# A hybrid attention block on 8 cores: branch-output slices loaded and split head by head, gating out of PSUM, tanh for sigmoid, VectorE and GpSimd interleaved by waits

## The chip, the cores and the metric

One Trainium2 chip, 8 cores. Each core computes 128 of the 1024 rows of the output and everything that these rows need. The metric is the device time in microseconds of the slowest core; the lower the better.

## The reference

One residual layer over x (1 x 1024 x 1024, float32), cut to what matters:

```python
h = rms_norm(x, pre_norm_g)
qa, ka, va, ga, cq, ckv, kr, gb, gm = split(h @ w_in)
oa = swa_sink_attention(qa, ka, va, a_sinks)          # branch A: window of 128, 8 heads of 64
ya = (oa * silu(ga)) @ a_w_o
q  = rms_norm(cq, g) @ b_w_uq                         # branch B: 8 heads, 64 + 32 rotary
kn, vb = rms_norm(ckv, g) @ b_w_ukv
ob = chunk_causal_block_attention(q, [kn, rope(kr)], vb)
yb = (ob * silu(gb)) @ b_w_o
g  = sigmoid(gm)                                      # two gates of 1024 columns each
out = (g[0] * ya + g[1] * yb) @ w_out
x  = x + rms_norm(out, post_norm_g)
```

## The kernel before

All arithmetic is at float32 accuracy by splitting: every factor is written as a high part (`_h`, made by a ScalarE copy into the rounded type fp32r) and a low part (`_l`, the float32 value minus the high part, made by VectorE or GpSimd), and each product is three matmuls (`product`, lines 1058 to 1060: high by high, low by high, high by low), here of 128 x 128 by up to 512 columns.

Weights come from HBM in slices of 128 x 1024 float32 (512 KB), in the order of the list SLICES, by DMAs that SyncE (SP) issues one after the other; each waits until its place in a ring of raw buffers is free. `split_hi(n)` is ScalarE's high half of slice n (line 476), `split_lo(n)` the low half, on VectorE (line 751) or, for the slices named in POOL_LO, on GpSimd (line 390). The low half overwrites the raw slice. Four slices of the branch outputs (OWN_SLOT: w_bo 1, w_ao 2, w_ao 3, w_bo 3) have places of their own, which lie over the keys, so that their loads wait until the scores of all heads are done (b_s).

The program is five instruction streams written out by hand, with semaphores between them; nothing is reordered. Stages, by the time in the profiled core: the latents of all 1024 rows and the projections of the own rows (to 60 us), branch A's attention, values and keys of branch B (to 100), a loop over the 8 heads of branch B (100 to 147), and the tail (to the end).

In the loop, for head h: scores in two PSUM banks (banks 0 and 1 for even heads, 2 and 3 for odd ones), `b_max` (VectorE, line 941), `b_exps` (ScalarE, 669), the turn of the probabilities by TensorE in two halves (`turn_probs`, line 1063), their high half (`probs_hi`, 686) and low half (`probs_lo`, 936), and `values` (line 1315, banks 6 and 7 by pairs of heads). Between them TensorE does `filler` slices: the 16 slices of the merge gates w_gm (`merge_gates`, four to a block of 512 columns, bank 5), whose result `gm_copy` (662) takes out of PSUM after each block, then w_ao 0 and w_ao 1. `values_sum` (950, 953) adds the four parts of a pair's values into u_b.

The tail: `rden_b` is the reciprocal of the softmax denominators; VectorE multiplies gb by it (1019, 1021), TensorE turns gb (bank 3), ScalarE copies it to gT_b (709). `gated(half)` multiplies u_b by gT_b and splits the result into ub_h and ub_l, all in SBUF on VectorE (960, 962, 964). `branch_out` multiplies the gated branches with w_ao and w_bo into banks 0 to 3, half hf of the columns to bank b0 + hf. ScalarE applies the sigmoid to gm (715 to 720) after loading that table (483). `merge_a` and `merge_b` (970, 976, 978) form mrg; TensorE turns it (`merged_T`, banks 4 and 5), `merged_hi` and `merged_lo` (678, 983) split it into mT_h and mT_l, and `output` multiplies with the eight slices of w_out. Last, the row norm (728 to 732), the scaling and the residual (1046 to 1051), and the stores.

Of the kernel before, what the change touches and what calls it, by code (L numbers as in the profile page):

```python
# [95 lines left out]
POOL_LO = [SLOT["w_gb", 0], SLOT["w_gb", 3], SLOT["w_uv", 0]] + [SLOT["w_gm", _i] for _i in (*range(6), *range(7, 4 * NGM, 2))]  # L96
POOL_LO += [SLOT["w_bo", 0], SLOT["w_bo", 2], SLOT["w_bo", 1], SLOT["w_ao", 3], SLOT["w_out", 0], SLOT["w_out", 2]]


# [1414 lines left out]
```

## Time and profile before

| | us |
|---|---|
| runs of before, median (range, number) | 189.56 (188.78 to 190.35, 2) |
| the profiled execution | 189.26 |
| its span on the slowest core (core 3) | 187.5 |
| spans of the other cores | 184.1 to 187.2 |
| busy: TensorE, VectorE, ScalarE, GpSimd | 172.4, 151.8, 144.3, 72.6 |

The profile is of one execution on the slowest core; times in rows count from the first instruction of that core. Everything below is read from it. PE is TensorE (PEld its weight loads), DVE VectorE, ACT ScalarE, POOL GpSimd, SP SyncE, and SPq its queue of DMA issues. The matmuls are pipelined, so that a row's duration is longer than the distance from one matmul to the next.

### The profile page before, as it was taken

To read this page: it belongs to the slowest core of one execution; us is meant where nothing else is said; L and a number is where in the kernel's file an instruction comes from. 1 tells how busy PE (TensorE), PEld (TensorE's weight loads), DVE (VectorE), ACT (ScalarE), POOL (GpSimd) and SP (SyncE) were. 2 spreads that over 40 slices of the span, in tenths; PEclk is the share of its full clock that TensorE was granted. 3 is DMA by queue.
4 is the path that set the end of the run, shared out by engine and by line. 5 is a ranking of instruction groups with operands and counts; after the bars stand their busy time and mean duration, and the time that the engine had idled before them with its cause. 6 is when DMAs were issued, how large, how long until landed. Compare 5 with 4: busy or idle time off the path is not lost.

```text
span 187.5 us, 2775 instructions; the slowest of 8 cores (184.1 to 187.5 us)
## 1 busy us (share of the span) xinstructions
PE 172.4 (92%) x987; PEld 149.2 (80%) x987; DVE 151.8 (81%) x219; ACT 144.3 (77%) x241; POOL 72.6 (39%) x57
## 2 busy tenths in 40 slices
PE   7999979999999999999999999999999865697980
PEld 7899969998789799888678788888888754385970
DVE  0569779999997999979867895876849999989942
ACT  3599599669998997888999877696879499335871
POOL 0370000039005629900581680654465577505001
PEclk9999999999999999999999999999999998799997
DMA  5999999974967342999002375574556899954502
GB/s 118 238 289 273 296 326 320 332 251 133 316 247 241 104 138 50 262 247 281 6 0 67 131 227 155 206 216 160 152 157 208 212 277 299 353 213 111 228 2 112
DMA packets 12095, 37.27 MB, mean 199 GB/s; under 512 B 1792, under 2 KB 2208, under 8 KB 12080
## 3 DMA queue, kind: packets, MB, share of 16 engines
q1 hardware_dynamic: 10944, 34.87, 60.6%
q0 software_dynamic: 992, 2.21, 5.8%
q8 instruction: 8, 0.13, 0.3%
q14 instruction: 7, 0.06, 0.1%
q10 hardware_dynamic: 144, 0.00, 0.0%
HBM read 34.72 MB, written 0.52 MB: 188 GB/s over the span
## 4 chain that ended last, share of the span: by engine, by line
PE 59%; DVE 20%; DMA 13%; issue 3%; ACT 2%; SPq 1%; POOLq 1%; ACTq 0%; DVEq 0%
PE ps L1058 14%; PE ps L1060 14%; PE ps L1059 13%; DMA xwraw<-in_xw 10%; PE ps L1063 7%; DVE w_l L751 4%; DMA raw<-in_w_bo 3%; PE ps L1315 3%; DVE xacc L775 3%; PE ps L1286 2%; PE ps L1287 2%; PE ps L1285 2%; DVE ub_l L964 2%; DVE xr_l L787 2%; DVE c L800 2%
## 5 line engine op out<-in xcount | busy, mean ns | idle before, releaser
L390 POOL TENSOR_TENSOR w_l<-raw,w_h 128x1024 fp32r<-128x1024 f32 x18 | 48.1, 2676 | 63.6 <-ACT w_h L476 63.6
L476 ACT ACTIVATE w_h<-raw 128x1024 fp32r<-128x1024 f32 (+1 forms) x47 | 46.7, 1024 | 6.4 <-DMA raw<-in_w_bo 2.9
L751 DVE TENSOR_TENSOR w_l<-raw,w_h 128x1024 fp32r<-128x1024 f32 (+1 forms) x29 | 34.6, 1215 | 0.6 <-DVE stats L805 0.3
L1058 PE MATMUL ps<-w_h,xo_h 128*128 128x512 f32 (+2 forms) x80 | 29.9, 374 | 0.1
L1060 PE MATMUL ps<-w_h,xo_l 128*128 128x512 f32 (+2 forms) x80 | 29.2, 365 | 0.0
L1059 PE MATMUL ps<-w_l,xo_h 128*128 128x512 f32 (+2 forms) x72 | 26.0, 361 | 0.0
L936 DVE TENSOR_TENSOR pT<-ps,pT 128x512 fp32r<-128x512 f32 x16 | 10.9, 690 | 10.0 <-ACT pT L686 9.9
L1058 PEld LDWEIGHTS ps<-w_h,xo_h 128*128 128x128 f32 x80 | 15.1, 188 | 3.8 <-DVE w_lx L751 0.5
L1060 PEld LDWEIGHTS ps<-w_h,xo_l 128*128 128x128 f32 x80 | 15.1, 188 | 2.4
L686 ACT ACTIVATE pT<-ps 128x512 fp32r<-128x512 f32 x16 | 9.4, 594 | 7.8 <-PE ps L1063 7.6
L1059 PEld LDWEIGHTS ps<-w_l,xo_h 128*128 128x128 f32 x72 | 13.6, 189 | 1.8
L787 DVE SCALAR_TENSOR_TENSOR xr_l<-xwraw,stats,xr_h 128x768 fp32r<-128x768 f32 (+1 forms) x9 | 8.4, 928 | 4.6 <-ACT xr_h L499 4.5
L398 POOL TENSOR_TENSOR c<-c,stats 128x256 f32<-128x256 f32 x1 | 0.6, 612 | 27.4 <-DVE stats L803 27.4
L499 ACT ACTIVATE xr_h<-xwraw,stats 128x768 fp32r<-128x768 f32 (+1 forms) x8 | 7.1, 891 | 3.5 <-DMA xwraw<-in_xw 3.5
L941 DVE TENSOR_REDUCE stats<-ps 128x1 f32<-128x1024 f32 x8 | 9.7, 1216 | 0.1
L1063 PE MATMUL ps<-ident,p_b 128*128 128x128 f32 x64 | 9.4, 272 | 0.0
L669 ACT ACTIVATE p_b<-ps,stats 128x1024 f32<-128x1024 f32 x8 | 8.9, 1115 | 0.5 <-DVE stats L941 0.5
L1315 PEld LDWEIGHTS ps<-pT,v_hl 128*128 128x128 f32 x64 | 8.7, 189 | 0.7
L1315 PE MATMUL ps<-pT,v_hl 128*128 128x256 f32 x64 | 8.9, 281 | 0.0
L775 DVE TENSOR_TENSOR xacc<-xacc,xsq 128x1024 f32<-128x1024 f32 x7 | 8.5, 1220 | 0.1
L1063 PEld LDWEIGHTS ps<-ident,p_b 128*128 128x128 f32 x64 | 7.6, 140 | 1.1
L781 DVE SCALAR_TENSOR_TENSOR xo_l<-xwraw,stats,xo_h 128x256 fp32r<-128x256 f32 x8 | 3.9, 483 | 5.5 <-ACT xo_h L492 5.3
(255 smaller groups left out, 471.9 us busy)
## 6 DMA issues: line engine op xcount, KB each, us to landing
raw<-in_w_gm SPq DMA_DIRECT2D x16, 512.0 KB, 4.6
raw<-in_w_out SPq DMA_DIRECT2D x8, 512.0 KB, 9.1
xwraw<-in_xw SPq DMA_DIRECT2D x7, 384.0 KB, 11.1
xwraw<-in_xw SPq DMA_DIRECT2D x8, 272.0 KB, 9.3
raw<-in_w_gb SPq DMA_DIRECT2D x4, 512.0 KB, 7.9
raw<-in_w_cq SPq DMA_DIRECT2D x4, 384.0 KB, 14.4
raw_x<-in_w_qa SPq DMA_DIRECT2D x3, 512.0 KB, 17.0
raw<-in_w_ga SPq DMA_DIRECT2D x3, 512.0 KB, 5.5
```

Of the source, the lines that this page charges most:

```text
L390: pool.tensor_tensor(lo, src, hi.bitcast(f32), ALU.subtract).then_inc(lo_pool, 1)
L476: act.activation(hi, src, ACT.Copy).then_inc(hi_ready(n)[0], 1)
L751: dve.tensor_tensor(lo, src, hi.bitcast(f32), ALU.subtract).then_inc(lo_ready(n)[0], 1)
L775: dve.tensor_tensor(xacc[:, :], xacc[:, :], xsq[:, k % 2, :], ALU.add).then_inc(x_acc, 1)
L787: dve.scalar_tensor_tensor(xr_l[:, s, a:b], x_rest[:, a:b], g, xr_h[:, s, a:b].bitcast(f32), ALU.mult, ALU.subtract)\
L936: dve.tensor_tensor(pT[:, h % 2, ts, 1, :], ps[:, turn_bank(h, half), :].rearrange("p (t q) -> p t q", q=P), pT[:, h % 2, ts, 0, :].bitcas ...
L941: dve.tensor_reduce(nmax_b[:, h:h + 1], ps[:, 2 * (h % 2):2 * (h % 2) + 2, :].rearrange("p b c -> p (b c)"), AX.X, ALU.max, negate=True).t ...
L1058: mm(out, l_h, r_h, start=first, stop=False)
L1059: mm(out, l_h, r_l, start=False, stop=False)
L1060: return mm(out, l_l, r_h, start=False, stop=last)
L1063: return nc.tensor.transpose(out, src, ident[0:src.shape[0], 0:src.shape[0]])
L1315: ins = mm(ps[:, 6 + p % 2, e * 2 * P:(e + 1) * 2 * P], values_of(t)[:, p, 2 * e:2 * e + 2, :].rearrange("p s d -> p (s d)"), pT[:, e, t, ...
```

## The change

1. All eight slices of w_ao and w_bo have places of their own: the raw and low part over the low keys of head i, the high part over the high keys of head i. Slice i is loaded once the scores of head i are done (b_s at 2(i + 1)), behind the gate slices 8, 10, 12, 14, 15, 15 and the w_out slices 0, 1 on SP's queue. ScalarE makes the high halves of the first four in heads 3 to 6 (EARLY_HI), of the others behind the loop. w_out 4 gets a high part of its own, w_out 5 to 7 raw places over xo_h, free when the last gate block is done.
2. w_ao 0 and 1 leave the loop's fillers; all of w_ao and w_bo is multiplied from head 7's turn on.
3. The gate rows of B are divided by the denominators in two parts: six heads in head 5 (VectorE, one product), two heads behind the loop (ScalarE, two scalings). TensorE turns them in two parts (`turn_gates`, into bank 0 and bank 6). `gated(i)` multiplies in place in PSUM, `gated_hi` (ScalarE) and `gated_lo` (VectorE) split out of PSUM, for three pairs in head 6, for the last pair behind its values. gT_b is gone.
4. The sigmoid is written as (1 + tanh(x / 2)) / 2. Both gates' silu and the merge gates take the tanh out of PSUM (the scale is rxh, half of rx); the 1 is added in the multiplications that follow, the halves go into the scale of gb and ga and into the 0.5 of merged_hi and merged_lo. gm needs one ScalarE pass and no second table.
5. merge_a multiplies in place in PSUM; merge_b's sum reads that and tmp_b.
6. POOL_LO is another list, and GpSimd waits ahead of w_bo 1 for VectorE's low half of w_bo 0, ahead of w_bo 3 for that of w_ao 3, ahead of w_out 1 for that of w_out 0.
7. The loads of x_own and post_g wait for ya_done 1 (they lie over two of the slices' places), and the buffers of the last stage have other addresses.

```diff
-OWN_SLOT = [SLOT[s] for s in (("w_bo", 1), ("w_ao", 2), ("w_ao", 3), ("w_bo", 3))]
+OWN_SLOT = list(range(SLOT["w_ao", 0], SLOT["w_out", 0]))
+OUT_SLOT = [SLOT["w_out", _i] for _i in range(5, 8)]
...
-POOL_LO += [SLOT["w_bo", 0], SLOT["w_bo", 2], SLOT["w_bo", 1], SLOT["w_ao", 3], SLOT["w_out", 0], SLOT["w_out", 2]]
+POOL_LO += [SLOT["w_ao", 0], SLOT["w_gm", 13], SLOT["w_gm", 15]]
+POOL_LO += [SLOT["w_ao", 1], SLOT["w_bo", 1], SLOT["w_bo", 2], SLOT["w_ao", 2], SLOT["w_bo", 3], SLOT["w_out", 1]]
...
-                    sp.wait_ge(b_s, 2 * BH)
+                    sp.wait_ge(b_s, 2 * (OWN_SLOT.index(n) + 1))
...
+            own_after = [SLOT["w_gm", i] for i in (8, 10, 12, 14, 15, 15)] + [SLOT["w_out", i] for i in (0, 1)]
...
-        AHEAD_HI, AHEAD_LO = (0, 1, 3, 5, 7, 9, 12, 15), (0, 1, 3, 5, 7, 9, 11, 15)
+        AHEAD = (0, 1, 3, 5, 7, 9, 11, 11)
+        EARLY_HI = {3: 0, 4: 1, 5: 2, 6: 3}
+        U_PARTS = ((0, 3), (3, NPAIR))
...
+                if n == SLOT["w_bo", 1]:
+                    pool.wait_ge(*lo_ready(SLOT["w_bo", 0]))
+                if n == SLOT["w_bo", 3]:
+                    pool.wait_ge(*lo_ready(SLOT["w_ao", 3]))
+                if n == SLOT["w_out", 1]:
+                    pool.wait_ge(*lo_ready(SLOT["w_out", 0]))
...
-                act.activation(out[:, :], ps[:, bank(unit), :], ACT.Sigmoid, scale=rx[:, 0:1]).then_inc(unit_hi, 1)
+                act.activation(out[:, :], ps[:, bank(unit), :], ACT.Tanh, scale=rxh).then_inc(unit_hi, 1)
...
-                act.activation(gm[:, blk, :], ps[:, 5, :], ACT.Copy, scale=rx[:, 0:1]).then_inc(gm_out, 1)
+                act.activation(gm[:, blk, :], ps[:, 5, :], ACT.Tanh, scale=rxh).then_inc(gm_out, 1)
...
+            def gated(i):
+                a, b = U_PARTS[i]
+                dve.wait_ge(gbT_done, i + 1)
+                dve.wait_ge(b_sum, b)
+                gate = turned_gate(a, b)
+                dve.tensor_tensor(gate, gate, u_b[:, a:b, :].rearrange("p k s -> p (k s)"), ALU.mult).then_inc(ub_mul, 1)
...
-                dve.tensor_tensor(mrg[:, cs], ps[:, hf, :], gm[:, hf, :], ALU.mult).then_inc(mrg_a, 1)
+                dve.scalar_tensor_tensor(ps[:, hf, :], gm[:, hf, :], 1.0, ps[:, hf, :], ALU.add, ALU.mult).then_inc(mrg_a, 1)
...
-                dve.tensor_tensor(mrg[:, cs], mrg[:, cs], tmp_b[:, cs], ALU.add).then_inc(mrg_set, 1)
+                dve.tensor_tensor(mrg[:, cs], ps[:, hf, :], tmp_b[:, cs], ALU.add).then_inc(mrg_set, 1)
...
+            turn_probs(BH - 1, 0)
+            turn_probs(BH - 1, 1)
+            pe.wait_ge(ua_lo, 1)
             pe.wait_ge(ub_lo, 1)
-            pe.wait_ge(gbT_out, 1)
-            branch_out("w_bo", 0, 2, ub_h, ub_l, yb_done)
-            branch_out("w_bo", 2, 2, ub_h, ub_l, yb_done)
+            out_a(0)
+            pe.wait_ge(b_sum, 3)
+            turn_gates(1)
+            values(BH - 1)
+            out_a(1)
+            out_b(0)
             pe.wait_ge(ub_lo, 2)
-            branch_out("w_bo", 1, 2, ub_h, ub_l, yb_done)
-            branch_out("w_ao", 2, 0, ua_h, ua_l, ya_done)
-            branch_out("w_ao", 3, 0, ua_h, ua_l, ya_done, (0,))
+            out_b(1)
+            out_b(2)
+            out_a(2)
+            out_a(3)
...
             merged_T(0)
-            branch_out("w_ao", 3, 0, ua_h, ua_l, ya_done, (1,))
-            branch_out("w_bo", 3, 2, ub_h, ub_l, yb_done)
+            out_b(3)
```

TensorE from head 6's values on, before (own_ are the slices with places of their own, gb the gate rows, ua the gated branch A; v_hl the values):

```order
L1315 MATMUL ps<-pT,v_hl_74 128x256 x2
L1063 MATMUL ps<-ident,p_b 128x128 x8
L1058 MATMUL ps<-w_h,ua_h 128x512
L1059 MATMUL ps<-w_l,ua_h 128x512
L1060 MATMUL ps<-w_h,ua_l 128x512
L1058 MATMUL ps<-w_h,ua_h 128x512
L1059 MATMUL ps<-w_l,ua_h 128x512
L1060 MATMUL ps<-w_h,ua_l 128x512
L1063 MATMUL ps<-ident,gb 128x128 x4
```

The same place in the changed kernel:

```order
L1368 MATMUL ps<-pT,v_hl_74 128x256 x2
L1116 MATMUL ps<-ident,p_b 128x128 x8
L1111 MATMUL ps<-own_h,ua_h 128x512
L1112 MATMUL ps<-own_l,ua_h 128x512
L1113 MATMUL ps<-own_h,ua_l 128x512
L1111 MATMUL ps<-own_h,ua_h 128x512
L1112 MATMUL ps<-own_l,ua_h 128x512
L1113 MATMUL ps<-own_h,ua_l 128x512
L1116 MATMUL ps<-ident,gb 128x128
```

Four turned gates stood here; now one, the other three stand ahead of the last gate slice in head 6.

ScalarE from the last probabilities on, before:

```order
L686 ACTIVATE pT<-ps 128x4x128 x2
L709 ACTIVATE gT_b<-ps 128x512
L476 ACTIVATE own_h<-own_raw 128x1024
L483 ACT_TABLE_LOAD
L483 ACTIVATE stats<-stats 128x1
L476 ACTIVATE own_h<-own_raw 128x1024 x2
L715 ACTIVATE gm<-gm 128x2x512
L476 ACTIVATE own_h<-own_raw 128x1024
L476 ACTIVATE w_h<-raw 128x1024
L718 ACTIVATE gm<-gm 128x512
L720 ACTIVATE gm<-ps,stats 128x512
```

Now, from the end of head 6 on:

```order
L518 ACTIVATE own_h<-own_raw 128x1024
L754 ACTIVATE gb<-gb,stats 128x64 x2
L716 ACTIVATE ub_h<-ps 128x384
L518 ACTIVATE own_h<-own_raw 128x1024
L729 ACTIVATE pT<-ps 128x4x128 x2
L703 ACTIVATE gm<-ps,stats 128x512
L518 ACTIVATE own_h<-own_raw 128x1024 x3
L716 ACTIVATE ub_h<-ps 128x128
L518 ACTIVATE w_h<-raw 128x1024 x4
```

The gating's high part stands ahead of the last probabilities, and the table load and the three later passes over gm are one.

VectorE behind the last probabilities, before:

```order
L936 TENSOR_TENSOR pT<-ps,pT 128x4x128 x2
L960 TENSOR_TENSOR u_b<-u_b,gT_b 128x256
L962 CAST ub_h<-u_b 128x256
L964 TENSOR_TENSOR ub_l<-u_b,ub_h 128x256
L950 TENSOR_REDUCE u_b<-ps 64x128 x2
L953 TENSOR_TENSOR u_b<-ps,u_b 64x128 x2
L960 TENSOR_TENSOR u_b<-u_b,gT_b 128x256
L962 CAST ub_h<-u_b 128x256
L964 TENSOR_TENSOR ub_l<-u_b,ub_h 128x256
L751 TENSOR_TENSOR own_l<-own_raw,own_h 128x1024
L970 TENSOR_TENSOR mrg<-ps,gm 128x512
```

Now, from the low half of head 6's second probabilities on:

```order
L982 TENSOR_TENSOR pT<-ps,pT 128x4x128
L1073 RECIPROCAL stats<-stats 128x2
L1015 TENSOR_TENSOR ps<-ps,u_b 128x384
L1020 TENSOR_TENSOR ub_l<-ps,ub_h 128x384
L795 TENSOR_TENSOR own_l<-own_raw,own_h 128x1024
L982 TENSOR_TENSOR pT<-ps,pT 128x4x128 x2
L996 TENSOR_REDUCE u_b<-ps 64x128 x2
L999 TENSOR_TENSOR u_b<-ps,u_b 64x128 x2
L1015 TENSOR_TENSOR ps<-ps,u_b 128x128
L1020 TENSOR_TENSOR ub_l<-ps,ub_h 128x128
L1026 SCALAR_TENSOR_TENSOR ps<-gm,ps 128x512
```

Three pairs are gated ahead of head 7's probabilities, and the gating's operands stand in PSUM.

## Rows read from the trace of the kernel before

**Rows 1.** Time line of TensorE, loop: start us, duration, engine, line, out<-in.

```profile
123.27 1.12 PE L1315 MATMUL ps<-pT,v_hl 128*128 128x256 f32 x8
...
135.26 1.11 PE L1315 MATMUL ps<-pT,v_hl 128*128 128x256 f32 x8
...
141.28 1.10 PE L1315 MATMUL ps<-pT,v_hl 128*128 128x256 f32 x8
142.21 0.60 PE L1063 MATMUL ps<-ident,p_b 128*128 128x128 f32 x4
...
143.58 0.39 PE L1059 MATMUL ps<-w_l,xo_h 128*128 128x512 f32 x1
143.81 0.39 PE L1060 MATMUL ps<-w_h,xo_l 128*128 128x512 f32 x1
```

**Rows 2.** The same, tail, with idle time and its releaser.

```profile
150.26 0.66 PE L1063 MATMUL ps<-ident,gb 128*128 128x128 f32 x4 [0.90 <-DVE gb L1021]
151.40 0.50 PE L1058 MATMUL ps<-w_h,ua_h 128*128 128x512 f32 x1 [0.48 <-DVE w_l L751]
156.79 0.51 PE L1058 MATMUL ps<-w_h,ub_h 128*128 128x512 f32 x1 [2.77 <-DVE ub_l L964]
162.83 0.50 PE L1058 MATMUL ps<-own_h,ub_h 128*128 128x512 f32 x1 [1.75 <-DVE ub_l L964]
172.92 0.66 PE L1063 MATMUL ps<-ident,mrg 128*128 128x128 f32 x4 [1.12 <-DVE mrg L978]
181.78 0.28 PE L1060 MATMUL ps<-w_h,mT_l 128*128 128x256 f32 x1
```

**Rows 3.** Time line of VectorE.

```profile
135.75 1.21 DVE L751 TENSOR_TENSOR w_l<-raw,w_h 128x1024 fp32r<-128x1024 f32 x1
140.00 0.69 DVE L936 TENSOR_TENSOR pT<-ps,pT 128x512 fp32r<-128x512 f32 x1 [1.83 <-ACT pT L686]
151.67 1.29 DVE L936 TENSOR_TENSOR pT<-ps,pT 128x512 fp32r<-128x512 f32 x2 [0.33 <-ACT pT L686]
153.95 2.32 DVE L962 CAST ub_h<-u_b 128x256 fp32r<-128x256 f32 x1
156.31 0.42 DVE L964 TENSOR_TENSOR ub_l<-u_b,ub_h 128x256 fp32r<-128x256 f32 x1
170.69 2.17 DVE L978 TENSOR_TENSOR mrg<-mrg,tmp_b 128x512 f32<-128x512 f32 x1
```

**Rows 4.** Time line of ScalarE.

```profile
130.86 0.60 ACT L686 ACTIVATE pT<-ps 128x512 fp32r<-128x512 f32 x1 [0.98 <-PE ps L1063]
133.88 2.00 ACT L476 ACTIVATE w_h<-raw 128x1024 fp32r<-128x1024 f32 x2
136.85 0.60 ACT L686 ACTIVATE pT<-ps 128x512 fp32r<-128x512 f32 x1 [0.39 <-PE ps L1063]
150.09 1.06 ACT L476 ACTIVATE w_h<-raw 128x1024 fp32r<-128x1024 f32 x1 [2.89 <-DMA raw<-in_w_bo]
153.58 1.28 ACT L483 ACT_TABLE_LOAD   x1
160.50 0.67 ACT L720 ACTIVATE gm<-ps,stats 128x512 f32<-128x512 f32 x1
```

**Rows 5.** Time line of GpSimd.

```profile
135.95 3.27 POOL L390 TENSOR_TENSOR w_l<-raw,w_h 128x1024 fp32r<-128x1024 f32 x1 [2.73 <-ACT w_h L476]
...
151.22 2.41 POOL L390 TENSOR_TENSOR w_l<-raw,w_h 128x1024 fp32r<-128x1024 f32 x1 [1.56 <-ACT w_h L476]
153.64 2.48 POOL L390 TENSOR_TENSOR own_l<-own_raw,own_h 128x1024 fp32r<-128x1024 f32 x1
```

**Rows 6.** Stages: busy us per engine (instructions), PEclk, DMA share, GB/s; and landing us.

```profile
128.00:145.00 17.00, 17.00 (x99) 14.62 (x98) 13.26 (x20) 13.80 (x20) 9.04 (x3) 1.00 0.59 181
152.00:160.00 8.00, 5.22 (x23) 4.20 (x22) 7.80 (x11) 7.93 (x11) 6.51 (x3) 0.89 1.00 299
...
raw<-in_w_gm SPq DMA_DIRECT2D x12, 512.0 KB, 4.4
```

More of the change, by code:

```diff
@@ L72 @@
         _slots = range(NRAW + NRAW_X)
-    elif _n < SLOT["w_uq", 0] or _n > SLOT["w_out", 3]:
+    elif _n < SLOT["w_uq", 0]:
         _slots = range(NRAW)
-    elif _n in (SLOT["w_out", 2], SLOT["w_out", 3]):
-        _slots = range(NRAW_B, NRAW)
+    elif _n in OUT_SLOT:
+        _slots = [NRAW + NRAW_X + OUT_SLOT.index(_n)]
     else:
@@ L354, in _ @@
                 load_k(k)
-            for n in range(len(SLICES)):
+            own_after = [SLOT["w_gm", i] for i in (8, 10, 12, 14, 15, 15)] + [SLOT["w_out", i] for i in (0, 1)]
+            for n in RING:
                 load_slice(n)
+                for i, after in enumerate(own_after):
+                    if after == n:
+                        load_slice(OWN_SLOT[i])
+            sp.wait_ge(ya_done, 1)
             sp.dma_start(x_own[:, :], d["x"]).then_inc(last_in, 16)
@@ L1337, in branch_out, with out_a, out_b, turn_gates @@
                     ins.then_inc(done_sem if i % 2 else w_used, 1)
-            def filler(i):
-                if i < 4 * NGM:
-                    merge_gates(i)
-                else:
-                    if i == 4 * NGM:
-                        pe.wait_ge(ua_lo, 1)
-                        pe.wait_ge(b_exp, BH - 1)
-                    branch_out("w_ao", i - 4 * NGM, 0, ua_h, ua_l, ya_done)
+            def out_a(i):
+                branch_out("w_ao", i, 0, ua_h, ua_l, ya_done)
+            def out_b(i):
+                branch_out("w_bo", i, 2, ub_h, ub_l, yb_done)
+            def turn_gates(i):
+                a, b = U_PARTS[i]
+                pe.wait_ge(*((b_gate_last, 1) if i else (b_gate, 1)))
+                for p in range(a, b):
+                    ins = turn(turned_gate(a, b)[:, (p - a) * P:(p - a + 1) * P], gb[:, p * P:(p + 1) * P])
+                ins.then_inc(gbT_done, 1)
             for c in range(2):
@@ L1357, in _ @@
             pe.wait_ge(*freed(("kn", 1, 3)))
-            filler(0)
-            filler(1)
-            for h in range(BH):
+            merge_gates(0)
+            merge_gates(1)
+            for h in range(BH - 1):
                 turn_probs(h, 0)
```

190 lines of the change are left out of this document (103 added, 87 removed).

## The prediction

> **What bounds the kernel now.** I read the page first, then the list of who waited for whom, then the last 50 us engine by engine in order of time. By the page TensorE is busy 92% of the span, so an edit pays only where TensorE stands still. Up to head 7 it doesn't stand still: in the loop a head takes 6.0 us (the value products of head 4 begin at 135.26, those of head 5 at 141.28), one 128x512 product follows the next after 0.23 us (143.58 to 143.81), and no row of the loop carries a wait [rows 1]. (A row's own duration is 0.17 longer than the distance to the next, since matmuls are pipelined.) From 142.21 (the turn of head 6's probabilities) to 182.06 (end of the last product, 181.78 + 0.28) it is another picture [rows 1, 2]: that is 39.85 us. The work in it: values 0.93 a head (141.28 to 142.21), four turns of 128 columns 0.43 (0.60 less 0.17), and a product of 512 columns (6.02 - 0.93 - 2 x 0.43) / 18 = 0.235, since a head has 6 score and 12 gate products. So 12 products of the merge gates are 2.8, 48 of the two branch outputs 11.3, 48 or their equal in half width of the output projection 11.3, four half turns of probabilities 1.7, the turned gates 0.4, two turns of merged rows 0.9, two heads of values 1.9. Sum 30.3 us. So 9.55 us of the tail are stalls and slow products, and that is the most that any edit of the tail can give.
>
> Where they are: the gate of the branch (150.26), a low half (151.40), ub_l twice (156.79 and 162.83), the merged rows (172.92) [rows 2]; they add up to 7.0 us, and the rest are smaller gaps and the stretch from 152 to 160, whose granted clock is 0.89 [rows 6], behind the first ub_l wait. Three things lie behind the waits. The first w_bo slice lands late: ScalarE waits 2.89 us for it at 150.09, since the branch slices are loaded from about 144 on, with DMA at share 1.00 by 152 to 160 [rows 4, 6]. A table load at 153.58 takes 1.28 us. And VectorE's short operations are long: a 128x256 cast takes 2.32 us, the merge of 128x512 2.17, while a 128x256 subtraction takes 0.42 at 156.31 [rows 3]. Five are like this in the tail, all with SBUF operands only, and each ends 0.15 to 0.6 us behind a GpSimd low half that was under way; for the cast at 153.95 it is the one of 153.64 + 2.48 [rows 5]. Operations with one input in PSUM are unhurt: two of 128x512 take 1.29 us together from 151.67, in the middle of GpSimd's 151.22 to 153.63. The other way round, VectorE's low half at 135.75 makes GpSimd's at 135.95 take 3.27 instead of 2.41 [rows 3, 5]. So two SBUF inputs on VectorE and a GpSimd operation exclude each other, and the one that comes first runs. The Trainium skill says so in "SBUF — State Buffer", Who interferes with whom: "The single rule: only the shared port pair causes contention, and it's an exclusive lock." [...]
>
> **The change part by part.** Ahead of the loop the order shows one table load and one small activation less on ScalarE (1.28 us as at 153.58), one 128x512 scaling more on VectorE (bounds 0, and 0.69 as at 140.00 plus a GpSimd operation of 2.41; I take 0.5). TensorE's list of waits has none between the first stage and the gate at 150.26, and ScalarE's gain stands against VectorE's loss there: 0.
>
> In the loop, ScalarE gets a third 1.0 us high half in heads 3 and 4 (head 5 had three before, head 6 none: now one). It is idle 0.98 us ahead of 130.86, where head 4 begins, but only 0.39 ahead of 136.85, because the gate copy stands there [rows 4]. So head 3's is hidden; head 4's makes the gate copy end at 137.5 where TensorE wants the bank at 137.35: 0.25 us (bounds 0 and 1.0). The tanh takes the copy's place, at the 0.67 us of the sigmoid out of PSUM at 160.50 [rows 4]. VectorE's gate rows of the first three pairs (about 0.75, between the 0.42 of 256 columns and twice the 0.69 of 512) fall into its 1.83 us idle ahead of 140.00, after GpSimd's operation ends at 139.2 [rows 3, 5]. Six slices of 512 KB are loaded between the gate slices, on SP's queue. The wait of each is for the scores of head i, which are over when it comes to issue, apart from the last (head 7's, 140). Per head 3 slices (1.57 MB) in 6.0 us are 262 GB/s; 128 to 145 us shows 181 GB/s at share 0.59, which is 307 at share 1 [rows 6]. A gate slice has time: its slot comes free when the slice five before it has been multiplied, which for w_gm 7 is when head 2's values begin (123.27), and w_gm 12's high half begins at 133.88, 10.6 us later; the load takes 4.4 [rows 1, 4, 6]. I take 0; bound above in the second rival.
>
> Now the tail, walked with these durations: high half 1.0 (133.88, two in 2.00), low half 1.2 on VectorE and 2.4 on GpSimd, 512 columns 0.6 on ScalarE (136.85) and 0.7 on VectorE (140.00), 384 columns 0.5 and 0.55 between these and the 0.42 of 256, 0.1 for a handover; clock as in the loop [rows 3 to 6]. The 384-column multiplication reads and writes PSUM, which no row shows; its bounds are 0.42 (256 columns) and 1.4 (twice 512), taken 0.55. Head 6: turn at 142.45; VectorE now takes the maximum of head 7 before w_gm 14, so this low half ends at 143.25 and TensorE waits 0.45 for it; GpSimd's w_gm 15 comes behind it, 145.6, 0.1 us. Values(6) end at 148.0, the two turns of head 7 at 148.9. The gating of the first three pairs: denominator 146.8, product 147.35, high 147.95, low 148.55. It lies wholly beside head 6, and the wait for ub_l that cost 2.77 is gone. w_ao 0 to 150.35; the last gate turned, 150.5. ScalarE does w_bo 2 and head 7's high halves to 150.1, VectorE's low ones to 151.05, so values(7) 150.5 to 151.6 with 0.15 of waiting. w_ao 1 and w_bo 0 (both long split) to 154.4, and the last pair is summed, gated and split by 154.3: the second ub_l wait (1.75) is gone. GpSimd does w_bo 1, 2 and w_ao 2 without a break, 149.8 to 157.0; TensorE wants them at 154.4, 155.8 and 157.2. VectorE's w_ao 3 is shut out until 157.0 and ends 158.2, wanted 158.6. Merge 159.6, turn 160.0 to 160.45. w_bo 3 on GpSimd starts only when w_ao 3 is done: 160.65, so 0.25 us of waiting, to 162.1. w_out 0's low half waits for the same GpSimd operation: 161.85, mT_l 162.55, so 0.55. w_out 1 on GpSimd 161.9 to 164.3, 0.3. The second merge ends at 164.6, no wait (1.12 before), then w_out 2 and 3 by 166.9 and one each 1.15 us to 172.5, all ahead of need but the first (0.05). Last product ends at 174.95.
>
> The sum: 39.85 - 30.3 = 9.55 us, less 0.25 + 0.45 + 0.1 + 0.15 + 0.25 + 0.55 + 0.3 + 0.05 = 2.1 of stalls that are left or new, and 0.35 for handovers in the walk: 7.1 us (by the walk alone 182.06 - 174.95). What follows the last product (182.06 to the last store) is as before. The profiled execution took 189.26 us for a span of 187.5, between the two runs of before (188.78 and 190.35, median 189.56). 189.26 - 7.1 = 182.2 us. Without any stall it would be 189.26 - 9.55 = 179.7. What a measurement of this kernel can tell from no change is about 2%: 185.8 to 193.3.
>
> **The rivals.** First, order by luck. At 135.75 VectorE is 0.2 us ahead of GpSimd at the lock; in head 6 the two come equally close, and w_gm 14 is what TensorE waits for. If GpSimd is first, VectorE loses 2.4 us there, and if ScalarE's third high half delays the high halves of heads 4, 5 and 6 by the 0.6 us that I take once, the loop gets 1.8 longer: 182.2 + 4.2 = 186.4. For it: the margin is 0.2 us. Against: the four heads before had the same order each time (135.75 and 135.95 is the last of them [rows 3, 5]). The Trainium skill ("SBUF — State Buffer", Who interferes with whom) says that issue order decides who blocks; the pair at 135.75 and 135.95 agrees, and by the rule the price is the same.
>
> Second, slower than before: the loads. Memory is shared with seven cores that all load the same sizes at the same moment. If it gives the loop no more than the 181 GB/s that it took from it before, a head's 1.57 MB take 8.7 us against 6.0, for heads 3 to 6 10.8 us: 182.2 + 10.8 = 193.0. It turns the gain into a loss below 202 GB/s (1.57 MB in 6.0 + 7.1/4 us). Against it: 299 GB/s in 152 to 160, when the other cores load their slices as well [rows 6].
>
> Third, VectorE operations on PSUM wait for the lock too once they write PSUM and read an SBUF operand, or they cost the 1.4 us of the bound. The first gating has 0.35 us to spare, the second 0.1, the merge 0.4: with 2.4 us at one and 0.7 at another, 182.2 + 2.3 = 184.5. For it speaks only that no row shows the shape. That tanh needs a table of its own beside exp is excluded: the instruction list of the changed kernel has no table load between the gate's and the last square root's.
>
> **How the numbers follow.** The walk (within a microsecond or two either way, 180.0 to 184.5) 0.68, first rival 0.17, third 0.10, second 0.05. The range goes from 180.0 (0.3 over the floor) to 186.6, past the first rival. Faster by over 2% (under 185.8): the walk, the third and 0.03 to 0.05 of the first, 0.82. Within 2%: 0.13. Slower: 0.05, the loads.
>
> **What would show it.** Right: no wait of ScalarE for a w_bo slice; no product behind ub_l waiting over 0.5 us; VectorE's merges 0.7 us each; values of heads 3 to 6 still 6.0 to 6.5 us apart; stalls after head 7 under 2 us, the largest ahead of the output projection, for mT_l; last product about 32.5 us after the turn of head 6. Wrong: heads 4 to 6 over 6.6 us apart or DMA waits in them (second rival), a low half of w_gm 14 that ends 2 us late (first), the 384-column product over 1.5 us (third), or TensorE waiting for low halves of w_out 4 to 7, which would say that VectorE has become the bound.

## The result and the profile after

| | before | changed |
|---|---|---|
| median us (range, runs) | 189.02 (188.29 to 191.19, 10) | 181.36 (180.29 to 199.31, 11) |
| ratio, 95% interval | | 0.9578 (0.9549 to 0.9608) |
| profiled execution: us, span, slowest core | 189.26, 187.5, core 3 | 182.68, 180.9, core 4 |
| span of core 3 | 187.5 | 179.7 |

Forecast were 182.2 us and 7.1 us less than before. Measured are 181.36 and, by the medians, 7.7 less. (The run of 199.31 is a disturbed one and is not in the ratio.)

The slowest core of the profiled execution is another one than before: core 4, whose head 0 begins about 1 us later than core 3's, and that lies ahead of the loop. So core 3 is compared with itself. Time line of TensorE on core 3 of the changed kernel; the rows with L1368 are values, those with L1116 turns, and between them stand only products without a wait:

```profile
135.07 1.11 PE L1368 MATMUL ps<-pT,v_hl 128*128 128x256 f32 x8
...
141.29 1.10 PE L1368 MATMUL ps<-pT,v_hl 128*128 128x256 f32 x8
142.23 0.60 PE L1116 MATMUL ps<-ident,p_b 128*128 128x128 f32 x4
143.03 0.50 PE L1111 MATMUL ps<-w_h,xo_h 128*128 128x512 f32 x1 [0.20 <-DVE w_l L795]
146.75 1.12 PE L1368 MATMUL ps<-pT,v_hl 128*128 128x256 f32 x8
150.02 1.24 PE L1368 MATMUL ps<-pT,v_hl 128*128 128x256 f32 x8
159.49 0.60 PE L1116 MATMUL ps<-ident,mrg 128*128 128x128 f32 x4
163.69 0.50 PE L1111 MATMUL ps<-w_h,mT_h 128*128 128x512 f32 x1 [0.23 <-POOL w_l L425]
165.19 0.60 PE L1116 MATMUL ps<-ident,mrg 128*128 128x128 f32 x4
173.98 0.28 PE L1113 MATMUL ps<-own_h,mT_l 128*128 128x256 f32 x1
```

Head 5's values begin at 141.29, before at 141.28 [rows 1], and the last product ends at 174.26 instead of 182.06 [rows 2]: 7.8 us less, which is the whole difference of the spans. The five waits of 0.48 to 2.77 us that the rows named have become two of 0.20 and 0.23. I call this stretch, from the start of head 5's values to the end of the last product, the tail: 40.78 us before on core 3 (39.4 to 41.5 on the eight cores), 33.0 now (32.97 to 33.03 on all eight). In the changed kernel it repeats to 0.1 us from core to core, while the time of a run moves by 1 us, since the cores' first stages begin the loop up to 3.4 us apart. The experiments are read by it.

VectorE on core 3 of the changed kernel, the same columns:

```profile
135.56 1.21 DVE L795 TENSOR_TENSOR w_l<-raw,w_h 128x1024 fp32r<-128x1024 f32 x1
...
141.76 1.22 DVE L795 TENSOR_TENSOR w_l<-raw,w_h 128x1024 fp32r<-128x1024 f32 x1
...
146.47 0.54 DVE L1015 TENSOR_TENSOR ps<-ps,u_b 128x384 f32<-128x384 f32 x1
147.59 0.56 DVE L1020 TENSOR_TENSOR ub_l<-ps,ub_h 128x384 fp32r<-128x384 f32 x1 [0.57 <-ACT ub_h L716]
...
153.53 0.29 DVE L1020 TENSOR_TENSOR ub_l<-ps,ub_h 128x128 fp32r<-128x128 f32 x1 [0.34 <-ACT ub_h L716]
153.74 0.69 DVE L1026 SCALAR_TENSOR_TENSOR ps<-gm,ps 128x512 f32<-128x512 f32 x1
154.34 3.26 DVE L795 TENSOR_TENSOR own_l<-own_raw,own_h 128x1024 fp32r<-128x1024 f32 x1
157.52 0.67 DVE L1032 SCALAR_TENSOR_TENSOR tmp_b<-gm,ps 128x512 f32<-128x512 f32 x1
158.22 0.69 DVE L1034 TENSOR_TENSOR mrg<-ps,tmp_b 128x512 f32<-128x512 f32 x1
158.83 2.32 DVE L795 TENSOR_TENSOR w_l<-raw,w_h 128x1024 fp32r<-128x1024 f32 x1
161.07 0.68 DVE L1039 SCALAR_TENSOR_TENSOR mT_l<-ps,mT_h 128x512 fp32r<-128x512 f32 x1
```

And GpSimd:

```profile
135.76 3.27 POOL L425 TENSOR_TENSOR w_l<-raw,w_h 128x1024 fp32r<-128x1024 f32 x1 [0.35 <-ACT w_h L518]
141.96 3.27 POOL L425 TENSOR_TENSOR w_l<-raw,w_h 128x1024 fp32r<-128x1024 f32 x1 [2.92 <-ACT w_h L518]
145.19 2.40 POOL L425 TENSOR_TENSOR own_l<-own_raw,own_h 128x1024 fp32r<-128x1024 f32 x1
149.35 7.16 POOL L425 TENSOR_TENSOR own_l<-own_raw,own_h 128x1024 fp32r<-128x1024 f32 x3 [1.76 <-DVE own_l L795]
157.67 2.40 POOL L425 TENSOR_TENSOR own_l<-own_raw,own_h 128x1024 fp32r<-128x1024 f32 x1 [1.16 <-DVE own_l L795]
```

The gating, the multiplication in place and the merge take what their size asks (0.54, 0.29, 0.69, 0.69), in the middle of GpSimd's 145.19 to 147.59, 149.35 to 156.51 and 157.67 to 160.07. What still waits are two low halves with both inputs in SBUF: the one at 154.34 ends 1.1 us (its own work) behind GpSimd's 156.51, the one at 158.83 as much behind 160.07. Neither delays TensorE by more than 0.2 us.

The stage of the loop in which the loads were added, core 3 of the changed kernel (columns as in rows 6: us, busy of each engine, clock, DMA share, GB/s):

```profile
128.00:145.00 17.00, 16.80 (x97) 14.08 (x96) 13.85 (x21) 15.06 (x21) 11.97 (x4) 1.00 0.98 269
145.00:160.00 15.00, 15.00 (x82) 12.46 (x79) 12.83 (x20) 11.80 (x17) 12.07 (x6) 1.00 0.99 341
```

DMA moves 269 GB/s at share 0.98, where it moved 181 at 0.59 [rows 6]. The granted clock is 1.00 throughout, the upper of its two levels, where 152 to 160 us had 0.89 [rows 6]. Its loss is a part of its own of the 7.8 us. In the kernel before, core 3, the six products from 158.31 on are 0.43 us apart instead of 0.23:

```profile
158.31 0.63 PE L1058 MATMUL ps<-w_h,ub_h 128*128 128x512 f32 x1
...
160.45 0.63 PE L1060 MATMUL ps<-w_h,ub_l 128*128 128x512 f32 x1
```

That is 1.2 us of slow products on core 3. Core 5 has twelve of them and the longest tail (41.5); cores 0 and 7 have none (39.4 and 40.7). The changed kernel has none on any core.

### The profile page after: what moved, and what is told of

The parts are those of the page before. It is cut to its first block, busy times and chain, and to the rows that moved or that the text cites. A ratio compares the mean times of both kernels' runs of the same rounds, so it can differ in the third digit from the quotient of the medians.

```text
span 180.9 us, 2779 instructions; the slowest of 8 cores (177.4 to 180.9 us)
## 1 busy us (share of the span) xinstructions
PE 172.0 (95%) x987; PEld 150.3 (83%) x987; DVE 144.5 (80%) x219; ACT 139.9 (77%) x238; POOL 75.0 (41%) x58
## 4 chain that ended last, share of the span: by engine, by line
PE 76%; DMA 8%; DVE 6%; SPq 3%; issue 2%; ACT 2%; POOL 1%; POOLq 1%; DVEq 0%; ACTq 0%
PE ps L1111 17%; PE ps L1113 17%; PE ps L1112 17%; DMA xwraw<-in_xw 8%; PE ps L1116 8%; PE ps L1368 4%; PE ps L1150 2%; PE ps L1153 2%; PE ps L1339 2%; PE ps L1338 2%; PE ps L1340 2%; PE ps L1147 2%; DVE w_l L795 2%; PE ps L1317 1%; POOL w_l L425 1%
## 5 line engine op out<-in xcount | busy, mean ns | idle before, releaser
L425 POOL TENSOR_TENSOR w_l<-raw,w_h 128x1024 fp32r<-128x1024 f32 x15 | 42.0, 2800 | 51.5 <-ACT w_h L518 50.4
L518 ACT ACTIVATE w_h<-raw 128x1024 fp32r<-128x1024 f32 (+1 forms) x39 | 38.1, 1016 | 2.2 <-PE ps L1113 1.9
L795 DVE TENSOR_TENSOR w_l<-raw,w_h 128x1024 fp32r<-128x1024 f32 (+1 forms) x24 | 30.4, 1282 | 0.9 <-ACT w_h L518 0.8
L425 POOL TENSOR_TENSOR own_l<-own_raw,own_h 128x1024 fp32r<-128x1024 f32 x6 | 14.4, 2410 | 2.9 <-DVE own_l L795 2.9
L1116 PE MATMUL ps<-ident,p_b 128*128 128x128 f32 x64 | 9.4, 272 | 0.0
L1368 PEld LDWEIGHTS ps<-pT,v_hl 128*128 128x128 f32 x64 | 8.7, 189 | 0.7
L1368 PE MATMUL ps<-pT,v_hl 128*128 128x256 f32 x64 | 9.0, 283 | 0.0
```

Of the source, the lines that this page charges most:

```text
L425: pool.tensor_tensor(lo, src, hi.bitcast(f32), ALU.subtract).then_inc(lo_pool, 1)
L518: act.activation(hi, src, ACT.Copy).then_inc(hi_ready(n)[0], 1)
L795: dve.tensor_tensor(lo, src, hi.bitcast(f32), ALU.subtract).then_inc(lo_ready(n)[0], 1)
L1116: return nc.tensor.transpose(out, src, ident[0:src.shape[0], 0:src.shape[0]])
L1368: ins = mm(ps[:, 6 + p % 2, e * 2 * P:(e + 1) * 2 * P], values_of(t)[:, p, 2 * e:2 * e + 2, :].rearrange("p s d -> p (s d)"), pT[:, e, t, ...
```

## The experiments

Each is the changed kernel with the edit shown. Ratios are to the kernel before on the same chip. Their intervals are 0.7 to 1.7% wide, and cannot tell most of the edits from the changed kernel; the tail on eight cores can.

**1. The merge's sum in SBUF.**

```diff
-                dve.scalar_tensor_tensor(ps[:, hf, :], gm[:, hf, :], 1.0, ps[:, hf, :], ALU.add, ALU.mult).then_inc(mrg_a, 1)
+                dve.scalar_tensor_tensor(mrg[:, hf * W:(hf + 1) * W], gm[:, hf, :], 1.0, ps[:, hf, :], ALU.add, ALU.mult).then_inc(mrg_a, 1)
...
-                dve.tensor_tensor(mrg[:, cs], ps[:, hf, :], tmp_b[:, cs], ALU.add).then_inc(mrg_set, 1)
+                dve.tensor_tensor(mrg[:, cs], mrg[:, cs], tmp_b[:, cs], ALU.add).then_inc(mrg_set, 1)
```

> The changed kernel with one edit: merge_a writes mrg in SBUF, so that the sum of the merge has both inputs in SBUF, as before the change. Lock theory (two SBUF inputs on VectorE and a GpSimd operation exclude each other): the first sum meets GpSimd's low half of w_bo 3 (158.74 to 161.14 in the changed kernel) and takes about 2.5 us instead of 0.69, the turn of mrg is 1.4 us later; the second meets w_out 1's low half. Time 1.0 to 1.5 us over the changed kernel, ratio to before 0.963 to 0.966. Rival (the operand's place is of no account, the durations of before had another cause): both sums 0.7 us, no change, ratio 0.958.

Measured: ratio 0.9542 (0.9463 to 0.9621), tail 33.6 us. VectorE on core 4:

```profile
156.22 2.38 DVE L1034 TENSOR_TENSOR mrg<-mrg,tmp_b 128x512 f32<-128x512 f32 x1
```

and GpSimd on the same core:

```profile
155.67 2.39 POOL L425 TENSOR_TENSOR own_l<-own_raw,own_h 128x1024 fp32r<-128x1024 f32 x1 [1.16 <-DVE own_l L795]
```

The sum takes 2.38 us instead of 0.69 and ends 0.5 us behind GpSimd's 158.06: the lock is shown, with nothing but an operand's place changed. Its price was expected too high. TensorE waits 1.02 us for mrg, but two later waits (for w_bo 3 and w_out 1, on GpSimd) go, and 0.6 us are left instead of 1.0 to 1.5.

**2. The gating in SBUF.**

```diff
-                act.activation(ub_h[:, ks, :].rearrange("p k s -> p (k s)"), turned_gate(*U_PARTS[i]), ACT.Copy).then_inc(ub_hi, 1)
+                act.activation(ub_h[:, ks, :], u_b[:, ks, :], ACT.Copy).then_inc(ub_hi, 1)
...
-                dve.tensor_tensor(gate, gate, u_b[:, a:b, :].rearrange("p k s -> p (k s)"), ALU.mult).then_inc(ub_mul, 1)
+                dve.tensor_tensor(u_b[:, a:b, :].rearrange("p k s -> p (k s)"), gate, u_b[:, a:b, :].rearrange("p k s -> p (k s)"), ALU.mult).then_inc(ub_mul, 1)
...
-                dve.tensor_tensor(ub_l[:, ks, :].rearrange("p k s -> p (k s)"), turned_gate(*U_PARTS[i]),
-                                  ub_h[:, ks, :].rearrange("p k s -> p (k s)").bitcast(f32), ALU.subtract).then_inc(ub_lo, 1)
+                dve.tensor_tensor(ub_l[:, ks, :], u_b[:, ks, :], ub_h[:, ks, :].bitcast(f32), ALU.subtract).then_inc(ub_lo, 1)
```

> The changed kernel with the gated product written to u_b in SBUF and its high and low part split from there, so that the low part has both inputs in SBUF. Lock theory: the first gating meets no GpSimd operation (one ends at 148.66, the low part begins at 148.67): no change there. The last pair's low part (154.63 in the changed kernel, between GpSimd's back-to-back 150.44 to 157.6) waits for the boundary at 155.2: from the start of head 5's values to the last product 33.3 to 33.6 us, against 33.0 of the changed kernel. If VectorE does not get in at a boundary: until 157.6, 35.5. Rival (no lock on this shape): 33.0.

Measured: ratio 0.9564 (0.9531 to 0.9597), tail 33.05 to 33.12. On core 4 the last pair's low part on VectorE:

```profile
150.84 0.71 DVE L1020 TENSOR_TENSOR ub_l<-u_b,ub_h 128x128 fp32r<-128x128 f32 x1 [0.38 <-ACT ub_h L716]
```

and GpSimd beside it:

```profile
146.63 7.19 POOL L425 TENSOR_TENSOR own_l<-own_raw,own_h 128x1024 fp32r<-128x1024 f32 x3 [1.81 <-DVE own_l L795]
```

0.71 instead of 0.29: it ends at 151.55, just behind the second of the three operations (146.63 + 2 x 2.4 = 151.43). So a VectorE operation that already waits gets in between two queued ones of GpSimd. The low part of the first three pairs has both inputs in SBUF as well, meets no GpSimd operation and takes 0.56 us as before the edit: the place alone costs nothing. TensorE waits 0.29 us, and 0.1 is left of it, less than the 0.3 to 0.6 expected. "Gating out of PSUM" is by itself worth only that much.

**3. GpSimd without its three waits.**

```diff
-                if n == SLOT["w_bo", 1]:
...
-                    pool.wait_ge(*lo_ready(SLOT["w_bo", 0]))
-                if n == SLOT["w_bo", 3]:
-                    pool.wait_ge(*lo_ready(SLOT["w_ao", 3]))
-                if n == SLOT["w_out", 1]:
-                    pool.wait_ge(*lo_ready(SLOT["w_out", 0]))
```

> The changed kernel without GpSimd's three waits for VectorE's low halves. Lock theory: GpSimd does w_bo 1 from about 148.7 on, VectorE's low half of w_bo 0 is shut out until about 151.1 and with it head 7's low probabilities, so values(7) begin about 2 us later; later GpSimd is ahead and the waits for w_out 1 and mT_l go; net 1 to 1.8 us slower than the changed kernel, ratio 0.963 to 0.968. Rival (the waits only hold GpSimd back, which is idle 4.1 us behind them): 0.3 to 0.8 us faster than the changed kernel, ratio 0.954 to 0.957.

Measured: ratio 0.9559 (0.9479 to 0.9638), tail 33.9. VectorE's low half of w_bo 0 on core 4:

```profile
145.87 2.95 DVE L788 TENSOR_TENSOR own_l<-own_raw,own_h 128x1024 fp32r<-128x1024 f32 x1
```

and GpSimd, which now runs five operations without a gap:

```profile
142.97 12.84 POOL L425 TENSOR_TENSOR own_l<-own_raw,own_h 128x1024 fp32r<-128x1024 f32 x5
```

2.95 us instead of 1.22, so TensorE waits 1.54 us for head 7's low probabilities. GpSimd is done earlier and the wait for w_out 1 goes, but 0.9 us are left, a little under the 1 to 1.8 expected: an idle GpSimd is worth more here than a busy one. The ratio alone would also fit the rival; the tail and the two rows decide. The five operations take 12.84 us instead of 5 x 2.40, because VectorE's got in behind the second of them (142.97 + 4.8 = 147.77; its end is 148.82).

**4. High halves behind the loop.** (It shifts GpSimd's w_ao 0 behind w_gm 15 too, since that would otherwise wait for it.)

```diff
-        EARLY_HI = {3: 0, 4: 1, 5: 2, 6: 3}
+        EARLY_HI = {}
...
             gated_hi(0)
-            splits("w_bo", 2, 3)
+            splits("w_ao", 0, 2)
+            splits("w_bo", 0, 3)
```

> The changed kernel, slices loaded in the loop as there, but all their high halves behind the loop (none in heads 3 to 6) and GpSimd's low halves of w_ao 0 and 1 behind w_gm 15. If the early splits carry the gain: GpSimd has six low halves of 2.4 us to do from about 149.6 on instead of four, w_bo 3's ends near 165.3 instead of 161.1, TensorE waits 4 to 5 us more, ratio 0.980 to 0.985; heads 3 to 5 are 6.0 us apart, the 0.2 us of head 5 gone. If the loads carry it and the splits are hidden anyway: 0 to 1 us more, ratio 0.956 to 0.963.

Measured: ratio 0.9771 (0.9701 to 0.9841), tail 37.9. Who waited for whom, core 4, 139 to 178 us:

```profile
PE ps L1112 <- POOL own_l L425: 3.4, 2, 2.3
POOL own_l L425 <- ACT own_h L518: 3.3, 1, 3.3
```

Heads are 6.0 us apart again (0.2 less between the values of heads 4 and 5), the tail is 4.9 longer. The ratio is a little under the 0.980 to 0.985 expected. TensorE waits for GpSimd's low halves, GpSimd for ScalarE's high halves. This is the largest single part of the change, as far as this edit shows: it puts all of the high halves ahead of head 7's high probabilities, and another place behind the loop was not tried. It does not hang on the clock: cores 1, 5 and 6, where no product is at the lower level, have tails of 37.9 as well.

**5. As 4, and the loads behind the loop too.**

```diff
-                    sp.wait_ge(b_s, 2 * (OWN_SLOT.index(n) + 1))
+                    sp.wait_ge(b_s, 2 * BH)
...
-            own_after = [SLOT["w_gm", i] for i in (8, 10, 12, 14, 15, 15)] + [SLOT["w_out", i] for i in (0, 1)]
+            own_after = [SLOT["w_gm", 15]] * 8
```

> As the one with late splits, and the eight slices are loaded only when the scores of all heads are done, as before the change (behind w_gm 15 on SP's queue). Eight loads of 512 KB at 300 GB/s take 14 us from about 141 on, and w_out's come behind them. If early loading has a part of its own: 1 to 3 us more than with late splits alone (ratio 0.985 to 1.000), with ScalarE waiting for slices. If not: the same time as with late splits, within 0.5 us. Gate slices land in 4.4 us as before the change, not 5.5.

Measured: ratio 0.9884 (0.9799 to 0.9969), tail from 37.8 (core 4) to 41.1 us (core 1). On core 1:

```profile
ACT own_h L518 <- DMA own_raw<-in_w_bo: 2.7, 3, 2.3
PE ps L1369 <- DVE pT L983: 3.0, 1, 3.0
```

On some cores the late loads cost nothing beyond the late splits, on others 3.2 us: ScalarE waits 2.3 us for a slice, head 7's high probabilities stand behind it in its order, and TensorE waits 3.0 us for those. The slowest core sets the time, so early loading has a part of its own, up to 3 us. Not all of it is waiting: on core 1 eleven products are 0.43 us apart behind the stops, 2.2 us, on core 3 (tail 40.3) fourteen. Core 7, where none is, has a tail of 39.5, 1.6 more than in experiment 4. Gate slices land in 4.0 us here and in 5.4 with the early loads (core 1, 110 to 142).

**6. A table load in the tail** behind the last gate copy; nothing uses it.

```diff
+            load_table(ACT.Sigmoid)
```

> The changed kernel with one table load (sigmoid's, not used) and its small activation added on ScalarE, where head 7's gate copy is done, as the kernel before had one in the tail. ScalarE is 1.5 us later at three slices and at the last pair's high part, which waits 0.34 there: ub_h 1.15 later, the wait for the last ub_l about 1 us, part of it made up at w_bo 3's and w_out 1's waits: 33.4 to 34.1 us from head 5's values to the last product, against 33.0. Rival (the table load was hidden): 33.0 to 33.1. Rival (it lies whole on the path): 34.5.

Measured: ratio 0.9540 (0.9505 to 0.9574), tail 33.4. On core 3:

```profile
152.87 0.50 PE L1112 MATMUL ps<-own_h,ub_h 128*128 128x512 f32 x1 [1.07 <-DVE ub_l L1021]
```

As forecast: 1.07 us of waiting for ub_l, 0.4 left at the end.

**7. The low half of w_gm 14 ahead of head 7's maximum.**

```diff
-                if h + 2 < BH:
+                if h + 2 < BH - 1:
                     b_max(h + 2)
                 for n in ahead(h, AHEAD):
                     split_lo(n)
+                if h + 2 == BH - 1:
+                    b_max(h + 2)
```

> The changed kernel with VectorE's low half of w_gm 14 ahead of the maximum of head 7, as the kernel before had it. TensorE's wait ahead of w_gm 14 (0.37 us with the pipeline's start) goes, the maximum ends about 0.1 us before its exponential is wanted: 32.6 to 32.8 us from head 5's values to the last product, against 33.0. Rival (GpSimd's w_gm 15 is then late in its place, or the maximum is): 33.0 to 34.

Measured: ratio 0.9538 (0.9490 to 0.9587), tail 32.8. The wait ahead of w_gm 14 is gone on every core. On core 4 the values of heads 5 and 6 are 4.92 us apart instead of 5.49, but those of heads 6 and 7 are 3.63 apart instead of 3.26, so that 0.2 us are left. By the tail it is the shortest of all; the times can't tell it from the changed kernel.

**8. The gating of the first three pairs behind head 7's probabilities,** with w_ao 0 behind values(7). (TensorE's part is shown; ScalarE's `gated_hi(0)` and VectorE's `gated(0)` and `gated_lo(0)` move behind head 7's probabilities in the same way.)

```diff
             turn_probs(BH - 1, 1)
-            pe.wait_ge(ua_lo, 1)
-            pe.wait_ge(ub_lo, 1)
-            out_a(0)
+            turn_gates(0)
             pe.wait_ge(b_sum, 3)
             turn_gates(1)
             values(BH - 1)
+            pe.wait_ge(ua_lo, 1)
+            pe.wait_ge(ub_lo, 1)
+            out_a(0)
```

> The changed kernel with the first three pairs turned, gated and split behind head 7's probabilities instead of in head 6, with w_ao 0 behind values(7). Theory (the early gating takes a chain of three handovers off the path): 34.5 to 35.5 us from head 5's values to the last product, against 33.0. Rival (it would be hidden behind head 7's values, so that the early gating gave nothing once the loads are early): 33.0 to 33.3.

Measured: ratio 0.9634 (0.9595 to 0.9673), tail 34.3 on seven cores, 35.9 on core 2. On core 3:

```profile
147.88 1.25 PE L1368 MATMUL ps<-pT,v_hl 128*128 128x256 f32 x8 [0.63 <-DVE pT L982]
150.02 0.47 PE L1111 MATMUL ps<-own_h,ua_h 128*128 128x512 f32 x1 [0.90 <-issue]
```

Slower as forecast, by 1.3 us, a little less than forecast. With w_ao 0 behind the values nothing covers VectorE's and ScalarE's work. Core 2 has the same two waits, of 0.63 and 0.90 us, but behind them the clock fell to the lower level:

```profile
150.19 0.47 PE L1111 MATMUL ps<-own_h,ua_h 128*128 128x512 f32 x1 [0.90 <-issue]
150.50 0.46 PE L1112 MATMUL ps<-own_l,ua_h 128*128 128x512 f32 x1
150.76 0.63 PE L1113 MATMUL ps<-own_h,ua_l 128*128 128x512 f32 x1
```

From 150.76 on eight products are 0.43 us apart instead of 0.23, and that is the 1.6 us by which its tail is longer.

**9. The edits of 1, 2, 3, 6 and 8 together,** so that of the change in the tail the loads, the early splits, the one-pass tanh, the order of the slices and the gate rows in two parts stay.

> The changed kernel with five edits undone at once: merge sum in SBUF, gating in SBUF, no waits of GpSimd, one table load in the tail, gating behind head 7. What stays is the early loading and splitting (and the tanh in one pass). Alone the five cost 0.62, 0.08, 0.92, 0.39 and 1.28 us from head 5's values to the last product: if they add up, 36.3 us against 33.0 of the changed kernel and 39.1 to 41.0 of before, ratio about 0.975. If the lock makes them worse together (GpSimd never pauses, and VectorE has more operations with two SBUF inputs to fit in): 37 to 38.5. If they overlap in one wait: 34.5 to 35.5.

Measured: ratio 0.9815 (0.9729 to 0.9900), tail 37.7 on core 1, 38.6 to 39.0 on the others. Alone the five come to 3.3 us, together to 4.7 to 6.0; seven of the eight cores lie above all three forecasts. VectorE on core 4:

```profile
149.78 2.27 DVE L1014 TENSOR_TENSOR ub_l<-u_b,ub_h 128x384 fp32r<-128x384 f32 x1 [0.59 <-ACT ub_h L709]
```

GpSimd beside it:

```profile
143.60 8.03 POOL L425 TENSOR_TENSOR own_l<-own_raw,own_h 128x1024 fp32r<-128x1024 f32 x3
```

and the stage behind it, by stretches (columns as in rows 6):

```profile
152.00:158.00 6.00, 5.85 (x14) 4.62 (x15) 2.44 (x8) 6.00 (x8) 5.00 (x3) 0.50 0.48 185
```

The gating's low part, 0.56 us in the changed kernel and unharmed by its place in experiment 2, now falls into GpSimd's unbroken 143.60 to 151.63, and TensorE stands still 2.6 us. Then the granted clock is 0.50, that is the lower of its two levels (1.2 of 2.4 GHz), for 6 us: the products that follow are 0.43 us apart instead of 0.23.

```profile
152.15 0.77 PE L1104 MATMUL ps<-own_h,ua_h 128*128 128x512 f32 x1 [2.63 <-issue]
152.72 0.63 PE L1105 MATMUL ps<-own_l,ua_h 128*128 128x512 f32 x1
...
157.84 0.63 PE L1105 MATMUL ps<-own_l,ub_h 128*128 128x512 f32 x1
```

The slow products account for what the five cost beyond their sum. There are 8 of them on core 1 and 12 to 14 on the others, at 0.2 us each 1.6 and 2.4 to 2.8 us; without them the five cost 3.1 to 3.3 us on every core, which is their sum. So the waits add up, and the clock comes on top. Of the five alone only the late gating shows it, on one core (experiment 8).

**10. GpSimd first at the lock in head 6.**

```diff
                 for n in ahead(h, AHEAD):
+                    if n == SLOT["w_gm", 14]:
+                        dve.wait_ge(*lo_ready(SLOT["w_gm", 15]))
                     split_lo(n)
```

> The changed kernel with VectorE's low half of w_gm 14 made to wait for GpSimd's of w_gm 15, which is what the first rival of the prediction feared of the order at the lock. By its price (2.4 us at that place): w_gm 14's low half ends near 3.3 us after where it ends in the changed kernel, TensorE waits 2.6 to 3.0 us there instead of 0.37, and makes 0.1 to 0.5 of it up later: 35.1 to 35.7 us from head 5's values to the last product, ratio about 0.970. Rival (the stall is made up by later waits that go): under 34 us.

Measured: ratio 0.9882 (0.9842 to 0.9923), tail 39.0 to 39.5. Both expectations failed, the nearer of the two by 3.3 us or more. On core 4 VectorE:

```profile
143.35 3.35 DVE L795 TENSOR_TENSOR w_l<-raw,w_h 128x1024 fp32r<-128x1024 f32 x1 [2.51 <-POOL w_l L425]
```

GpSimd:

```profile
140.97 2.35 POOL L425 TENSOR_TENSOR w_l<-raw,w_h 128x1024 fp32r<-128x1024 f32 x1 [2.93 <-ACT w_h L518]
143.28 2.33 POOL L425 TENSOR_TENSOR own_l<-own_raw,own_h 128x1024 fp32r<-128x1024 f32 x1
```

and the stage behind it (columns as in rows 6):

```profile
146.00:152.00 6.00, 5.24 (x20) 4.31 (x21) 3.53 (x9) 1.52 (x3) 0.00 (x0) 0.72 0.46 171
```

VectorE is released at 143.35 by the end of w_gm 15, but GpSimd has begun w_ao 1 at 143.28, so it is shut out a second time, to 145.6. TensorE stands still 4.9 us instead of 2.6 to 3.0, and the clock of the stretch behind is 0.72: the next six products and the turn (146.76 to 150.27) take 3.5 us, where the same in the changed kernel (144.11 to 146.04 on its core 4) take 1.9, 1.6 us more. My expectation left out both: what GpSimd has queued behind the operation, and the clock after a long stop. The second shut-out comes of the semaphore, so this is not yet the price of GpSimd being first by chance.

## Why the prediction was right

**What bounds the kernel: right.** The tail was the place. All of core 3's 7.8 us are there, and 9.55 us were named as the most that it could give.

**The loads: right, with less room than the text made it look.** Heads stayed 6.0 us apart and no gate slice was waited for. The 307 GB/s at share 1 were an estimate; 269 at share 0.98 is what came, against 262 needed. The second rival (a loop held to 181 GB/s) did not happen, but the DMA engines are full, and a seventh slice in the same heads was not tried. (A busy share near 1 is no fixed rate: 145 to 160 us shows 341 GB/s at 0.99.)

**ScalarE's third high half: right.** Head 3's is hidden, head 4's delays the gate copy; 0.2 us measured (135.07 to 141.29, 6.2 instead of 6.0), 0.25 forecast. Experiment 4 gives them back.

**The walk: right in order and places, 0.7 us too slow at the end.** On core 3, forecast and measured: low part of the first gating 148.55 and 148.15; end of GpSimd's three 157.0 and 156.51; w_ao 3's low half 158.2 and 157.60; merge 159.6 and 158.91; w_out 0's low half 161.85 and 161.15; second merge 164.6 and 163.67; last product 174.95 and 174.26. Of the 0.7 us, 0.2 were there at the walk's start: the turn of head 6 was forecast at 142.45 and came at 142.23, since core 3 began head 4's values 0.2 us earlier than before (135.07 and 135.26), which cancels head 4's delay and is no merit of the walk. From there to the last product 32.0 us were measured and 32.5 forecast, that is 1.7 us above the work of 30.3 instead of 2.2. The step that was mis-sized is the term of the stalls that are left or new, 2.1 us, and 0.35 for handovers. The largest of them, 0.55 for mT_l, is about 0.2 (161.75, when TensorE gets there at 161.6); those of w_gm 15 and of w_out 4 are 0, that of values(7) about 0.1; w_bo 3's is 0.2 against 0.25, the wait for w_gm 14 0.37 against 0.45, and w_out 1's 0.39 against 0.3. The named largest stall, mT_l, is not the largest: w_out 1 and w_gm 14 are.

**The lock: right in kind, too narrow in words.** The prediction says that two SBUF inputs on VectorE and a GpSimd operation exclude each other. But the longest operation among its own rows of the lock, the cast of 2.32 us at 153.95 [rows 3], reads one operand from SBUF. The same cast for the other two pairs, in a gap of GpSimd (its operations end at 159.58 and begin at 160.15), takes 0.30:

```profile
159.91 0.30 DVE L962 CAST ub_h<-u_b 128x256 fp32r<-128x256 f32 x1
```

So a cast from SBUF to SBUF is shut out too. The forecast did not suffer, since in the changed kernel this part is ScalarE's, but whoever counts inputs alone would leave the cast where it was. The prediction also counted five such operations; the gating product at 152.88, 1.04 us for 256 columns, is a sixth.

**VectorE on PSUM: right.** The shape that no row had, a multiplication of 384 columns in place in PSUM, takes 0.54 us, forecast 0.55, so the third rival falls.

**The first rival: did not happen, and its price stays open.** VectorE came first in head 6 by 0.2 us (141.76 and 141.96), as in the heads before. No semaphore enforces it, but the margin is the same 0.2 us on all eight cores, so that the order is less a matter of luck than the prediction took it for. Forced the other way by a semaphore (experiment 10) it costs 6.0 to 6.5 us of tail, not 2.4. But part of that is the forcing: experiments 2 and 3 show that a VectorE operation which already waits gets in at the next boundary, so that by chance order one shut-out of 2.4 us would be expected. What the clock would do behind a stop of that length is not shown: in the kernel before, behind stops of 2.75 to 3.05 us, it fell on some cores and not on others. In the forced form the time is near 187 us (ratio 0.9882), just outside my range.

**The shares.** Against the tail of the changed kernel, single parts are worth 4.9 us (early high halves), up to 3.2 more (early loads), 1.3 (early gating), 0.9 (GpSimd's waits), 0.6 (merge out of PSUM), 0.4 (a table load), 0.1 (gating out of PSUM). They can't be added up to the 7.8 us: together they are more. The last five do add up to what they cost together (experiment 9), and the lower clock comes on top of it, as it did in the kernel before (1.2 us on core 3). The tanh in one pass beyond the table load, the order of the slices and the gate rows in two parts were not undone one by one, and their shares are open.

## What to carry to other kernels

Where VectorE and GpSimd split one kind of work in SBUF, look at every VectorE operation on the critical path with two SBUF inputs, and at casts from SBUF to SBUF: its price is its own time plus what is left of the GpSimd operation that it meets, and plus the next one if it is released only by that operation's end. Put one operand in PSUM, or hold GpSimd back behind the VectorE operation that the rest waits for; idle time of GpSimd was the cheaper loss here. Take work with no dependence (loads, high halves) into the loop's idle time first: it was worth more (4.9 us for the high halves alone) than the five other edits together (3.3). And count a long stop of TensorE at more than its length, since products at the lower clock can follow it.
